# First layer's input projection in three fp32r passes, its norm tile by tile, and the last expert's steps in another order

## What was changed

The input projection's panels are computed in three fp32r products each. The high parts of the transposed, normed x go to the place of `mix_xt`, the low parts to the place of `h`; x is loaded a second time into `h` by GpSimd's queue once the projection has ended. Weights are split in half panels, the low part in place of the weights, the high part in the unused tails of the ring's slots. The first norm goes tile by tile, with its roots on GpSimd, and the first two loads of weights go between those of x. The groups of a panel are accumulated half by half of the depth over all six banks. GpSimd adds the squares of the latents, so that one product per half sums them. The values use banks 0, 1, 4 and 7. In the experts the last expert's down weights are split in the step before, its h is transposed inside the down product of the expert before, and it has buffers and banks of its own. The weights of panel 1 are padded to 384 columns.

```diff
+        x_lo0 = nc.alloc_sbuf_tensor_at("x_lo0", [P, NT, D], F32R, offset=top[0])
...
         def setup_sp(sp):
-            for n in range(4):
-                sp.dma_start(h[:, 2 * n:2 * n + 2, :], A["x"].rearrange("(t p) d -> p t d", p=P)[:, 2 * n:2 * n + 2, :])\
-                  .then_inc(s_x[n], 16)
+            load_x(sp, 0, s_x[0])
             sp.dma_start(cols[:], A["cols"]).then_inc(s_load, 16)
+            sp.dma_start(gain[:], A["norm_mix"][0:1, :].partition_broadcast(P)).then_inc(norm0.s_g.sem, 16)
+            load_x(sp, 1, s_x[1])
+            load_unit(sp, in_units[0], IN_SRC[0][:, 0:4 * IN_W], 4 * IN_W)
+            for n in range(2, 4):
+                load_x(sp, n, s_x[n])
+            load_unit(sp, in_units[0] + 1, IN_SRC[0][:, 4 * IN_W:8 * IN_W], 4 * IN_W)
...
+        x_hi0 = nc.alloc_sbuf_tensor_at("x_hi0", [P, NT, D], F32R, offset=a0.at)
...
+        class InNorm:
+
+
+            def __init__(self):
+                self.s_g, self.s_xn = count("norm_gain", 16), count("norm_xn", NT)
+                self.s_sq, self.s_ms, self.s_rs, self.s_tr, self.s_xh, self.s_xl = (
+                    Count(sem("in_norm_" + n), 0) for n in ("squares", "mean", "root", "transposed", "x_hi", "x_lo"))
+                NormTranspose.prior = self
+
+            def square(self, act, t):
+                act.wait_ge(s_x[t // 2], 16)
+                if t:
+                    act.wait_ge(*self.s_sq(t))
+                act.activation(bank(6, 2), h[:, t, :], ACT.Square, scale=D ** -0.5, accum_out=ss[:, t:t + 1])\
+                   .then_inc(self.s_sq.sem, 1)
+
+            def pool(self, pool):
+                pool.wait_ge(s_load, 16)
+                for t in range(NT):
+                    one = rstd[:, t:t + 1]
+                    pool.wait_ge(*self.s_sq(t + 1))
+                    pool.tensor_tensor(one, ss[:, t:t + 1], eps_c, ALU.add).then_inc(self.s_ms.sem, 1)
+                    pool.wait_ge(*self.s_ms(t + 1))
+                    pool.tensor_tensor(one, one, cols[:, C_MHALF:C_MHALF + 1], ALU.pow).then_inc(self.s_rs.sem, 1)
+
+            def scale(self, dve, t):
+                dve.wait_ge(*self.s_rs(t + 1))
+                if t >= 4:
+                    dve.wait_ge(*self.s_tr(t - 3))
+                dve.scalar_tensor_tensor(qk[:, t % 4, :], h[:, t, :], rstd[:, t:t + 1], gain[:], ALU.mult, ALU.mult)\
+                   .then_inc(self.s_xn.sem, 1)
+
+            def transposes(self, pe, t):
+                pe.wait_ge(*self.s_xn(t + 1))
+                if t >= 2:
+                    pe.wait_ge(*self.s_xl(t - 1))
+                for k in range(KD):
+                    ins = pe.transpose(bank(2 * (t % 2), 2)[:, k * P:(k + 1) * P], qk[:, t % 4, k * P:(k + 1) * P],
+                                       ident[:])
+                ins.then_inc(self.s_tr.sem, 1)
+
+            def x_hi(self, act, t):
+                act.wait_ge(*self.s_tr(t + 1))
+                act.activation(x_hi0[:, t, :], bank(2 * (t % 2), 2), ACT.Copy).then_inc(self.s_xh.sem, 1)
+
+            def x_lo(self, dve, t):
+                dve.wait_ge(*self.s_xh(t + 1))
+                dve.tensor_tensor(x_lo0[:, t, :], bank(2 * (t % 2), 2), x_hi0[:, t, :].bitcast(F32), ALU.subtract)\
+                   .then_inc(self.s_xl.sem, 1)
+
+            def act(self, act):
+                for t in range(4):
+                    self.square(act, t)
+                self.x_hi(act, 0)
+                self.square(act, 4)
+                self.x_hi(act, 1)
+                in_w_hi(act, 0)
+                self.x_hi(act, 2)
+                self.square(act, 5)
+                self.x_hi(act, 3)
+                self.square(act, 6)
+                self.square(act, 7)
+                for t in range(4, NT):
+                    self.x_hi(act, t)
+                in_w_hi(act, 1)
+
+            def dve(self, dve):
+                dve.wait_ge(*self.s_g(16))
+                self.scale(dve, 0)
+                self.scale(dve, 1)
+                for t in range(NT):
+                    self.x_lo(dve, t)
+                    if t == 2:
+                        in_w_lo(dve, 0)
+                    if t + 2 < NT:
+                        self.scale(dve, t + 2)
+                in_w_lo(dve, 1)
...
+        def in_hi(u, k, b, m):
+            if u % 2 == 0:
+                return ring_lo[:, k, W_TAIL + b * P:W_TAIL + b * P + m]
+            if k < 2:
+                return ring_lo[:, 4 + k, W_TAIL + b * P:W_TAIL + b * P + m]
+            return ring_lo[:, 3 * (k - 2) + b, B_TAIL:B_TAIL + m]
+
+        def in_split(u):
+
+            return 4 * (u // 2) + (4 if u % 2 else 1)
+
+        def in_used(u):
+            return (s_in, place("in", u // 2, 2, 1) + 1) if u % 2 else (s_iu, u // 2 + 1)
+
+        def in_w_hi(act, u):
+            full(act, in_units[0] + u)
+            if u >= 2:
+                act.wait_ge(*in_used(u - 2))
+            for k0, k1, hi in in_parts(u):
+                act.activation(hi, in_view(ring, u, k0, k1), ACT.Copy).then_inc(s_iwh, 1)
+
+        def in_w_lo(dve, u):
+            dve.wait_ge(s_iwh, in_split(u))
+            for k0, k1, hi in in_parts(u):
+                dve.tensor_tensor(in_view(ring_lo, u, k0, k1), in_view(ring, u, k0, k1), hi.bitcast(F32), ALU.subtract)\
+                   .then_inc(s_iwl, 1)
...
+        def in_products(pe, n, half, hf, b):
+            g, u = place("in", n, b, hf), 2 * n + half
+            if half == 0 and g >= 8:
+                pe.wait_ge(*reader[g - 8])
+            if half == 0 and g in (2, 3):
+                pe.wait_ge(*norm0.s_sq(NT))
+            m = 64 + ROPE if (n, b) == (1, 2) else P
+            for k in range(4):
+                w_hi = in_hi(u, k, b, m)
+                w_lo = ring_lo[:, in_slot(u), k * IN_W + b * P:k * IN_W + b * P + m]
+                x_hi, x_lo = (x[:, 4 * hf:4 * hf + 4, (4 * half + k) * P:(4 * half + k + 1) * P] for x in (x_hi0, x_lo0))
+                out = in_bank(g)[0:m, :].rearrange("p (t c) -> p t c", c=P)
+                pe.matmul(out, w_hi, x_hi, start=(half == 0 and k == 0), stop=False)
+                pe.matmul(out, w_hi, x_lo, start=False, stop=False)
+                ins = pe.matmul(out, w_lo, x_hi, start=False, stop=(half == 1 and k == 3))
+            if half:
+                ins.then_inc(s_in, 1)
+            elif (hf, b) == (1, 2):
+                ins.then_inc(s_iu, 1)
+
         def in_pe(pe):
-            for s, v in norm0.done:
-                pe.wait_ge(s, v)
-            for g, group in enumerate(GROUPS):
-                if g >= 8:
-                    pe.wait_ge(*reader[g - 8])
-                if group[0] == "in":
-                    n, b, hf = group[1:]
-                    u, w = in_units[n], IN_W[n]
-                    m = ROPE if (n, b) == (1, 2) else P
-                    po = 64 if m == ROPE else 0
-                    for k in range(KD):
-                        if b == 0 and hf == 0 and k % 4 == 0:
-                            full(pe, u + k // 4)
-                        lhs = ring[:, (u + k // 4) % RING, (k % 4) * w + b * P:(k % 4) * w + b * P + m]
-                        ins = pe.matmul(bank(g % 8)[po:po + m, :], lhs, xt0[:, k, hf * 512:(hf + 1) * 512],
-                                        start=(k == 0), stop=(k == KD - 1))
-                elif group[0] == "sq":
-                    m, hf = group[1:]
-                    pe.wait_ge(s_sq, 5)
-                    squares = LAT[m][4]
-                    for k, src in enumerate(squares):
-                        ins = pe.matmul(bank(g % 8), ones[:], src[:, hf * 512:(hf + 1) * 512],
-                                        start=(k == 0), stop=(k == len(squares) - 1))
-                else:
-                    m, hf = group[1:]
-                    pe.wait_ge(s_latn, 5)
-                    pe.wait_ge(s_wh[0], 16)
-                    ins = head_product(pe, bank(g % 8), m, hf, 0)
-                ins.then_inc(s_in, 1)
-                if group[0] == "in" and group[2:] == (2, 1):
-
-                    pe.wait_ge(s_in, g + 1)
-                    pe.nop().then_inc(unit_pe, 2)
+            for t in range(4):
+                norm0.transposes(pe, t)
+            pe.wait_ge(*norm0.s_xl(4))
+            for n in range(6):
+                for half in range(2):
+                    u = 2 * n + half
+                    pe.wait_ge(s_iwl, in_split(u))
+                    for hf in range(2):
+                        for b in range(3):
+                            if u == 0 and (hf, b) == (1, 0):
+                                pe.wait_ge(*norm0.s_xl(NT))
+                            in_products(pe, n, half, hf, b)
+                            if u == 0 and hf == 0:
+                                for t in ((4,), (5,), (6, 7))[b]:
+                                    norm0.transposes(pe, t)
+                            if u and hf == 0 and b == 0:
+                                pe.wait_ge(*in_used(u - 1))
```

(185 more changed lines are left out.)

12 lines of the change are left out of this document (4 added, 8 removed).

## The program it belongs to

```python
def conv_mla_mixer(hn, positions, w_in, conv_w, q_norm, w_q_up, kv_norm, w_kv_up, w_out):
    proj = hn @ w_in                       # hn = rms_norm(x, norm_mix[0]); w_in is 1024 x 2208
    xc, gb, gc, c_q, c_kv, k_pe = jnp.split(proj, EVEN_SPLITS, axis=-1)
    z = gc * xc                            # 512 channels, then a causal convolution of 3 taps
    ...
    y_a = gb * z
    q = (rms_norm(c_q, q_norm) @ w_q_up).reshape(B_, S_, MLA_HEADS, QK_NOPE + QK_ROPE)
    kv = (rms_norm(c_kv, kv_norm) @ w_kv_up).reshape(B_, S_, MLA_HEADS, QK_NOPE + V_DIM)
    ...                                    # rotary keys, causal attention over 8 heads
    return jnp.concatenate([y_a, y_b], axis=-1) @ w_out

def expert_block(args):                    # 32 experts, width 512, 128 rows each at a time
    x_blk, e = args
    return (jax.nn.silu(x_blk @ w_gate[e]) * (x_blk @ w_up[e])) @ w_down[e]

# per layer: h += mixer(norm(h)); h += moe(norm(h)); h += per_layer_embedding(h, p_i)
```

## Where the time went without the edit

| | before |
|---|---|
| median of 3 runs | 2543.76 us |
| profiled execution, its own time | 2543.47 us |
| its span in the profile | 2541.3 us |
| TensorE busy | 2381.4 us (94%) |
| VectorE, ScalarE, GpSimd busy | 1593.0, 1304.6, 324.1 us |
| mean granted TensorE clock | 0.971 |
| DMA | 524.92 MB, mean 207 GB/s |

### One profiled run, no edit

One profiled execution on the slowest core, in us unless ns is written; L12 is line 12 of the kernel. 1 busy time (PEld: TensorE's weight loads), 2 busy tenths in 40 slices (PEclk: granted clock), 3 DMA queues, 4 the chain that ended last, 5 costly groups with the idle time before them and its releaser, 6 DMA issues.

```text
span 2541.3 us, 29008 instructions
## 1 busy us (share of the span) xinstructions
PE 2381.4 (94%) x10524; PEld 1788.6 (70%) x10524; DVE 1593.0 (63%) x1394; ACT 1304.6 (51%) x1324; POOL 324.1 (13%) x258
## 2 busy tenths in 40 slices
PE   6999899989949999999989999999499999999897
PEld 3344366667638888888866887886388888888666
DVE  4051255552369888888966623523798888888664
ACT  3200033332237878787764424322478878787543
POOL 0000000000001222122212201000112222122130
PEclk9999999998969999999999999999799999999999
DMA  3100000200249999999973142203499999999721
GB/s 152 50 25 12 0 8 7 80 1 1 99 162 383 382 386 384 390 387 384 381 277 126 49 159 72 78 11 137 168 384 385 385 386 383 382 385 384 271 92 75
DMA packets 142115, 524.92 MB, mean 207 GB/s; under 512 B 18369, under 2 KB 19649, under 8 KB 137697
## 3 DMA queue, kind: packets, MB, share of 16 engines
q1 hardware_dynamic: 123616, 490.42, 51.0%
q0 software_dynamic: 18432, 33.60, 3.5%
HBM read 511.36 MB, written 46.14 MB: 219 GB/s over the span
## 4 chain that ended last, share of the span: by engine, by line
PE 91%; DVE 5%; ACT 1%; issue 1%; DMA 1%; SPq 0%; DVEq 0%; ACTq 0%; POOLq 0%
PE banks L1410 14%; PE banks L1412 14%; PE banks L1411 14%; PE banks L605 10%; PE banks L2048 7%; PE banks L449 5%; PE banks L451 5%; PE banks L450 5%; PE banks L580 3%; PE banks L840 2%; PE banks L1389 2%; PE banks L1734 2%; PE banks L875 2%; PE banks L860 1%; PE banks L1433 1%
## 5 line engine op out<-in xcount | busy, mean ns | idle before, releaser
L1376 DVE TENSOR_TENSOR m__lo<-ring,m__hi 128x2048 fp32r<-128x2048 f32 x384 | 862.9, 2287 | 134.7 <-ACT m__hi L1373 134.4
L1373 ACT ACTIVATE m__hi<-ring 128x2048 fp32r<-128x2048 f32 x384 | 720.9, 1911 | 122.5 <-PE banks L1412 87.4
L1410 PE MATMUL banks<-m__hi,m__xh 128*128 128x512 f32 x1024 | 406.6, 397 | 5.0 <-DVE m__xl L1505 4.7
L1412 PE MATMUL banks<-m__hi,m__xl 128*128 128x512 f32 x1024 | 401.0, 392 | 0.0
L1411 PE MATMUL banks<-m__lo,m__xh 128*128 128x512 f32 x1024 | 400.7, 391 | 0.0
L605 PE MATMUL banks<-mix_xt,ring 128*128 128x512 f32 (+1 forms) x576 | 248.7, 593 | 1.6 <-ACT mix_xt L306 0.8
L1410 PEld LDWEIGHTS banks<-m__hi,m__xh 128*128 128x128 f32 x1024 | 193.6, 189 | 45.3 <-DVE m__xl L1505 5.5
L1412 PEld LDWEIGHTS banks<-m__hi,m__xl 128*128 128x128 f32 x1024 | 193.2, 189 | 40.8
L1411 PEld LDWEIGHTS banks<-m__lo,m__xh 128*128 128x128 f32 x1024 | 193.6, 189 | 38.5
L1410 PE MATMUL banks<-m__hi,m__hh 128*128 128x512 f32 x512 | 201.7, 394 | 10.7 <-DVE m__hl L1512 10.7
L605 PEld LDWEIGHTS banks<-mix_xt,ring 128*128 128x128 f32 (+1 forms) x576 | 106.4, 186 | 143.1 <-issue 142.1
(11 more groups left out here) (287 smaller groups left out, 3639.9 us busy)
## 6 DMA issues: line engine op xcount, KB each, us to landing
ring<-w_gate SPq DMA_DIRECT2D x128, 1024.0 KB, 9.9
ring<-w_up SPq DMA_DIRECT2D x128, 1024.0 KB, 11.3
ring<-w_down SPq DMA_DIRECT2D x128, 1024.0 KB, 9.8
p_rows<-y_dram SPq DMA_DIRECT2D x16, 1024.0 KB, 5.5
ring<-w_in_o SPq DMA_DIRECT2D x16, 1024.0 KB, 5.5
xn_dram<-m_r_xn SPq DMA_DIRECT2D x16, 512.0 KB, 2.6
ring<-w_ple_gate SPq DMA_DIRECT2D x8, 1024.0 KB, 7.0
ring<-w_in_e SPq DMA_DIRECT2D x10, 768.0 KB, 5.9
```

What stands on the lines that cost most here:

```text
L1373: eng.activation(self.hi[:, slot, :], src, ACT.Copy).then_inc(self.s_hi.sem, 1)
L1376: eng.tensor_tensor(self.lo[:, slot, :], src, self.hi[:, slot, :].bitcast(F32), ALU.subtract)\
L1410: pe.matmul(o, xhk, wh_, start=st, stop=False)
L1412: ins = pe.matmul(o, xlk, wh_, start=False, stop=en)
```

## On the chip

Faster: a run takes 2.7% less time than it did.

The changed kernel takes 2473.12 us (2472.92 to 2475.03, 4 runs) where the kernel before takes 2543.07 us: 70 us less, a ratio of 0.9727 with a 95% interval of 0.971 to 0.9744. The forecast of 2471 us, 2460 to 2488, holds.

The account below looks back on a forecast made before the run. The prediction took TensorE to bound the first layer's projection and both expert loops. Its terms summed as 2543.8 - 53 - 5.3 - 6.2 - 16 + 8 = 2471 us, range 2460 to 2488.

Parts of the forecast that it names:

- That term: Input projection: three fp32r products for each fp32 one, so 864 products take 196 us where 249 us stood, 53 us less.
- a product costs 0.227 us: Price of an fp32r product, from an expert-loop step of 72 products in 17.72 us with 1.36 us of transposes off.
- The end of the experts: Splitting the last expert's weights earlier removes PE's wait and the slow clock behind it: 8 us, twice, 16 us.
- The values: Values' products go to banks the convolution doesn't hold, which hides the 6.2 us between 298.44 and 304.65.
- The squares: Adding the latents' squares ahead leaves 4 of 10 fp32 products in a stretch of 8.82 us: 5.3 us less.
- The 8 us set against the gains: Allowance for losses: half for the projection's start, half for the head products behind panel 3.
- the start: Projection waits for tile 3's low part, with transposes between first products; start at 30.80 us becomes worth 34 to 35.
- head 0's products behind panel 3: Head products need banks the convolution frees only after the latents' norm on VectorE: half of the 8 us loss.
- What the forecast feared most: Splits starve PE, halving its clock through the projection: 864 products at 0.43 us, 175 us more, about 2645 us; slower 0.03.

## Review

### Why the prediction was right, and which of its terms were not

**The main cause: cheaper products on an engine that hardly ever waits.** The 70 us are mostly the input projection's products. One product of 128 x 128 weights by 512 tokens took 0.8635 us in fp32 (a panel of 48 took 41.45 us) and takes 3 x 0.2323 = 0.697 us as three fp32r products (35 of them from 46.02 to 54.15 us); 288 of them make 248.7 and 200.7 us, 48 us less. With one fp32 product put back for each three in the changed kernel, all splits kept, the kernel took 2520.5 us, 47.4 more than the 2473.1 of the change. The splits of the weights, one or three instructions on ScalarE and as many on VectorE for each half panel, never kept PE waiting after the start: between 44 and 133 us PE has 0.0 us of idle time.

**That term was forecast at 53 us and is 48.** The price of an fp32r product was taken from the expert loop, 0.227 us by taking the transposes off a step. In the projection one takes 0.2323 us. The step that missed is "a product costs 0.227 us": 864 times 0.005 us. The attention's output projection, 33 products between 590.64 and 598.31 us before the change, and the per-layer embedding's, 42 between 1361.83 and 1371.59 us, also have one every 0.232 us; the former would have been the nearer row. The expert loop's own products run now at one rate and now at the other, and what decides it stays open.

**The end of the experts was forecast at 16 us and is 15 to 16.** The last expert's weights are now split while PE still works on the expert before. Before, PE idled 5.4 us (1309.20 to 1314.57; the forecast counted from 1309.69) and then ran 24 products at half clock for most of the way, 8.6 us in place of 5.6, at a mean granted clock of 0.65. With the old steps put back alone the kernel took 2486.6 us, 13.4 more by the medians and 15.3 by the ratios, and its trace shows 8.2 and 7.0 us in the two layers. The forecast counted the slow products as well as the wait, and needed both.

**The values were forecast at 6.2 us and are 9.** They now go to banks that the convolution does not hold. The wait itself was priced right. Left out was the clock behind it: the 32 instructions behind the wait took 16.8 us before, at a mean granted clock of 0.84 from 305 to 322 us, and 14.0 now. With two of four banks set back to ones that the convolution holds, the wait of 6.25 us and the slow products came back together and the kernel took 2481.8 us, 8.7 more. The forecast counted this pair, a wait and the slow products behind it, at the experts and missed it here.

**The squares were forecast at 5.3 us and are nothing.** GpSimd now adds the squares of the latents, so that TensorE sums them with four products in place of ten. The step that failed is that six products less are six products' time. In the new order the fourth group of squares stands in a bank that the first convolution frees only at 139.8 us, and PE reaches it 3.6 us early; the clock then falls to half for that product and nine more behind it. The four squares and the nine slow products last from 133.5 to 145.5 us, 12.0 us; ten squares' products (8.6 us) and the same nine at full clock (2.1 us) are 10.7. With the ten products put back the kernel took 2473.4 us, no difference, and its clock stayed full there. What the trace shows it to win there, 1 us or so, it had lost at its start, where some eight products ran at half clock that ran at full clock in the changed kernel. With the third and fourth group of squares in free banks it took 2471.0 us.

**The 8 us set against the gains were too much.** Half of them was for the start, half for head 0's products behind panel 3, which were to wait for the convolution's banks. The start: the first product comes at 24.32 in place of 30.80 us, but its first 12 products run at half clock, the transposes of four tiles stand between and PE waits 2.5 us for the last low parts. Counted back from 41.51 us, where the full stream of 108 products of panel 0 begins, the start is worth 33.1 us, 2.4 later than before, where 4 was allowed; this is read from the trace, no run undoes the start alone. The wait of the head products did not come: PE is busy without a break there. The same cause, a bank that the convolution holds, struck one panel earlier, at the squares. The two are linked: with the squares in free banks PE came earlier to the head products and did wait there, 1.4 us.

| term | forecast | measured |
|---|---|---|
| products | -53 | -48 by the trace, 47.4 when undone |
| values' wait and clock | -6.2 | -9.0 by the trace, 8.7 when undone |
| ends of the experts | -16 | -15.8 by the trace, 13.4 to 15.3 when undone |
| squares | -5.3 | 0 when undone |
| start, head products | +8 | +2.4 and 0, by the trace |
| sum | -72.5 | -70.0 |

The measured terms make 70.4 us; what is left is below the spread of the runs. That the sum came out so near is in part luck: the products and squares, forecast 10 us too high, were mostly met by the values, 3 us too low, and by 5.6 us of allowance that were not used. What the forecast feared most, a projection starved of splits at half clock and 175 us longer, never came near: the clock is 1.00 from 41.5 to 64 us, with VectorE busy 19.2 of 22.5 us.

### What to carry to other kernels

Price a product by the rows of the one that is most like it in shape and source, and check the price against a second place; 0.005 us times 864 and the squares, 5 us each, were the largest errors here. Before counting work taken off an engine as time gained, ask what it would wait for next: a group of products needs its bank, and the reader of that bank may be an engine that is late. The longer waits of TensorE had two prices here, the idle time and the slow products behind it: 6.3 us of waiting cost 9, and 5.4 us cost 8 to 9.

### What the runs showed of the hardware

One fp32 product took the time of 3.7 fp32r products of the same size: 0.8635 us against 0.2323 us, so that three fp32r products cost 81% of it. The Trainium skill's page "FP8 and Floating Point Precision", section "TensorE Precision Notes", says that a true fp32 product takes four passes through the array. By that rule a pass takes 0.216 us, an estimate, and an fp32r product of 0.2323 us is 7% dearer than a pass, which is why three cost more than 75%; the number of passes itself is shown by no run here.

An idle stretch of 3.6 us was followed by the lower clock: after 3.59 us without a product the changed kernel had a mean granted clock of 0.66 between 136 and 146 us, its products 0.43 us apart, that is 1.2 GHz, and back at 0.23 us, 2.4 GHz, from 145.5 us on. In the kernel with the old expert steps, whose code is the same up to there, the same place had a mean clock of 0.83, and both reached the end of panel 3 at 177.15 us. At the start, too, the slow part moved between executions of the same code: behind the wait for the last low parts of x (2.5 us) the changed kernel's products ran at full rate, and those of the kernel with the squares in free banks began at full rate at 41.38 us, were 0.43 us apart from 42.34 to 45.33 us, and then full again. The eight slow products are worth 1.6 us (8 times 0.2), and the code up to there is the same, so a difference as small needs medians of several runs.
